# Interleaving the down projection of one tile with the up projection of the next in a hybrid decoder layer

## The chip, the cores and the metric

One Trainium2 chip; the program runs on 8 cores at once, one batch element per core, with no exchange between cores. A time is the device time in microseconds (us) of the slowest core. In the profile PE is TensorE (matmul), PEld its weight loads, DVE is VectorE, ACT is ScalarE, POOL is GpSimd, SP is SyncE.

## The reference

For one core, x is 4096 positions by 1024 channels.

```python
proj = h @ w_in                                   # 1024 -> 2304
qa, ka, va, qb, kb, vb = ...                      # two mixers
oa = rms_norm(mixer_a(qa, ka, va, sinks_a), norm_a_g)
ob = rms_norm(mixer_b(qb, kb, vb), norm_b_g)
mix = jnp.concatenate([oa, ob], axis=-1) @ w_o
h = layer_norm(ALPHA * h + mix, ln1_g, ln1_b)
u = causal_dwconv(h @ w_up, conv_w, conv_b)       # 1024 -> 2*2816, 3 taps over positions
gate, val = u[..., :D_FF], u[..., D_FF:]
ff = (jax.nn.gelu(gate) * val) @ w_down           # 2816 -> 1024
h = layer_norm(ALPHA * h + ff, ln2_g, ln2_b)
```

## The kernel before

All activations are held transposed, channels on partitions. The kernel has three stages with a barrier after the first and the second.

**Stage A** (0 to about 380 us) makes proj for 8 tiles of 512 positions. `w_in` is loaded as bf16 in three column thirds (`t_win[c // 6]`), x tile by tile into two buffers `xb`; the same POOL queue copies `w_up`, `w_down` and `w_o` from f32 to bf16 copies in DRAM. Each tile is 144 matmuls.

**Stage B** (to about 1131 us) is the attention of both mixers. The change leaves it alone.

**Stage C** (the rest) walks over the 8 tiles again. A tile has four parts, each a list of units (closures that emit instructions), and the order in which units are emitted is the order on every engine's queue, since each engine executes its own list in order:

- `F_units(t)`, 20 units: a load (16 DMAs on SP), `u_rsq` (8 squares on ACT), `u_rmm` (8 matmuls, then Ln and Exp on ACT), `u_rn` (8 DVE operations), `u_wo` 0 to 7 (8 matmuls each, one DVE eviction into `x32`), and the first LayerNorm: two units of 8 ACT copies and squares, `u_mm` (16 matmuls against ones), `u_stats` (ACT Copy, Square, Ln, Exp with a table load, two DVE operations) and four `u_norm` units (4 DVE operations on `tmpA`, then 4 ACT operations that write `h1` and `h1b`).
- 22 up units `u_up(j)`: 16 matmuls into a gate bank and a value bank of PSUM, two ACT Identity operations (tap 2 and bias) into `yg`, `yv`, four long DVE operations (taps 1 and 0), for t > 0 four short ones and for all but the last tile two copies for the halo `uh`, then Gelu on ACT and the product into `gT[:, j, :]` on POOL. All of `yg` goes ACT, DVE, ACT, POOL.
- 8 down units `u_down(m)`, emitted in pairs (44 matmuls over all of `gT`, then two DVE evictions into `h1`), with weights `wd` in four buffers loaded from POOL's queue.
- `L2_units(t)`, 9 units: the second LayerNorm on `h1` (like the first, but with 2 ACT operations in each norm unit) and the store (8 DMAs on POOL).

There is one `gT`, so a tile runs its 22 up units, then its 8 down units. The main list of a tile is these 30 positions; the units of `L2_units(t - 1)` follow positions 0 to 8, those of `F_units(t + 1)` follow positions 8 to 28:

```python
L2pos = [0, 1, 2, 3, 4, 5, 6, 7, 8]
Fpos = [8, 9, 10, 12, 13, 14, 15, 16, 17, 18, 19, 20, 21, 22, ..., 28]
```

So the second LayerNorm, the RMS norm and `u_wo` stand among the up units, and the first LayerNorm from its second unit of squares on stands among the down units. Up units rotate over five PSUM banks (2 to 6), down units too; banks 0 and 1 belong to `F_units` and `L2_units`.

Helpers make most lines of the profile: L194 is a DMA, L198 a matmul, L207 an activation, L211 `tensor_tensor`, L216 `scalar_tensor_tensor`, L225 a DVE copy.

Of the kernel before, what the change touches and what calls it, by code (L numbers as in the profile page):

```python
# [15 lines left out]
TT = 512  # L16
# [148 lines left out]
def build_nc(upto="C", debug=False):  # L165
# [64 lines left out]
    with ExitStack() as es0:  # L230
        def sb(es, name, shape, dt):
            return es.enter_context(nc.sbuf_tensor("sb_" + name, shape, dt))
# [29 lines left out]
        with ExitStack() as esA:  # L262
            w_in_bf = sb(esA, "w_in_bf", [128, 8, 2304], BF16)
            xb = [sb(esA, f"xb{i}", [128, 8, TT], BF16) for i in range(2)]
            pj = [sb(esA, f"pj{i}", [128, 18, TT], BF16) for i in range(2)]
            t_win = [Tok() for _ in range(8)]
            t_xb = [Tok(), Tok()]
            t_pj = [Tok(), Tok()]
            dma("pool", xb[0][:], xT_v[:, :, 0:TT], "xb0", writes=[t_xb[0]])
            for g3 in range(3):  # L270
                dma("pool", w_in_bf[:, :, g3 * 768:(g3 + 1) * 768], w_in_v[:, :, g3 * 768:(g3 + 1) * 768],
                    f"win{g3}", writes=[t_win[g3]])
            dma("pool", xb[1][:], xT_v[:, :, TT:2 * TT], "xb1", writes=[t_xb[1]])
            for tti in range(NTT):
                b = tti % 2
                if 1 <= tti and tti + 1 < NTT:
                    nb_ = (tti + 1) % 2
                    dma("pool", xb[nb_][:], xT_v[:, :, (tti + 1) * TT:(tti + 2) * TT], f"xb{nb_}", writes=[t_xb[nb_]])
                dma("pool", wup_d[:, tti, :], w_up_v[:, tti, :], "wupc", writes=[t_wup[tti]])
                dma("pool", wdn_d[:, tti, :, :], w_down_v[:, :, tti * 128:(tti + 1) * 128], "wdnc", writes=[t_wdn])  # L280
                if tti == 0:
                    dma("pool", wo_d, w_o_v, "woc", writes=[t_wod])
                for c0 in range(0, 18, 2):
                    for kc in range(8):
                        for c in (c0, c0 + 1):
                            bk = c % 4
                            mm(banks[bk][:, :], w_in_bf[:, kc, c * 128:(c + 1) * 128], xb[b][:, kc, :],
                               kc == 0, kc == 7, reads=[t_win[c // 6], t_xb[b]], writes=[tbk[bk]])
                    for c in (c0, c0 + 1):
                        bk = c % 4  # L290
                        cp("act" if c % 2 == 0 else "dve", pj[b][:, c, :], banks[bk][:, :],
                           reads=[tbk[bk]], writes=[t_pj[b]])
                dma("sp", projT_v[:, :, tti * TT:(tti + 1) * TT], pj[b][:], f"pj{b}",
                    reads=[t_pj[b]], writes=t_proj)
# [162 lines left out]
        with ExitStack() as esC:  # L457
          if upto == "C":
            wo_bf = sb(esC, "wo_bf", [128, 8, D], BF16)
            NWD = 4  # L460
            wd = [sb(esC, f"wd{i}", [128, NJ, 128], BF16) for i in range(NWD)]
            wu = [sb(esC, f"wu{i}", [128, 8, 512], BF16) for i in range(2)]
            at = sb(esC, "at", [128, 8, TT], BF16)
            sq = sb(esC, "sq", [128, 8, TT], BF16)
            x32 = sb(esC, "x32", [128, 8, TT], F32)
            h1 = [sb(esC, f"h1_{i}", [128, 8, TT], F32) for i in range(2)]
            h1b = [sb(esC, f"h1b_{i}", [128, 8, TT], BF16) for i in range(2)]
            gT = sb(esC, "gT", [128, NJ, TT], BF16)
            ygs = [sb(esC, f"yg{i}", [128, TT], F32) for i in range(2)]
            yvs = [sb(esC, f"yv{i}", [128, TT], F32) for i in range(2)]  # L470
            tmpA = [sb(esC, f"tmpA{i}", [128, TT], F32) for i in range(2)]
# [5 lines left out]
            t_at = [Tok() for _ in range(8)]  # L477
            t_sq = [Tok() for _ in range(8)]
            t_x32 = [Tok() for _ in range(8)]
            t_h1 = [[Tok() for _ in range(8)] for _ in range(2)]  # L480
            t_h1b = [[Tok() for _ in range(8)] for _ in range(2)]
            t_gT = [Tok() for _ in range(NJ)]
            t_ygs, t_yvs = [Tok(), Tok()], [Tok(), Tok()]
            t_tmpA = [Tok(), Tok()]
            t_stA = [Tok() for _ in range(4)]
# [77 lines left out]

            def F_units(t):
                hb = t % 2
                tsl = slice(t * TT, (t + 1) * TT)
                units = []

# [29 lines left out]
                def u_wo(m):  # L598
                    def f():
                        bk = m % 2  # L600
                        for kc in range(8):
# [3 lines left out]
                            reads=[t_x32[m], tbk[bk]], writes=[t_x32[m]])  # L605
                    return f
                units += [u_wo(m) for m in range(8)]
                units += ln_units(x32, t_x32, C_L1G, C_L1B, h1[hb], t_h1[hb], h1b[hb], t_h1b[hb],
                                  lambda m: at[:, m, :], t_at, lambda m: sq[:, m, :], t_sq,
                                  stA, t_stA, tmpA, t_tmpA, 0, 1)  # L610
                return units

            def G_units(t):
                hb = t % 2
                units = []

                def u_up(j):
                    def f():
# [6 lines left out]
                        hv = []  # L625
                        for kc in range(8):
                            for half in range(2):
                                bk = 2 + ((2 * j + half) % 5)
                                mm(banks[bk][:, :], wu[cur][:, kc, woff + half * 128:woff + half * 128 + 128],
                                   h1b[hb][:, kc, :], kc == 0, kc == 7, reads=[t_wu[cur], t_h1b[hb][kc]], writes=[tbk[bk]])  # L630
                        for half, (ybuf, t_y) in enumerate(((yg, t_yg), (yv, t_yv))):
                            bk = 2 + ((2 * j + half) % 5)
                            cc = j + half * NJ
                            w0, w1, w2 = (col(C_CW + cc * 3 + kk) for kk in range(3))
                            hv.append((ybuf, t_y, bk, cc, w0, w1, w2))
# [18 lines left out]
                                cp("dve", uh[:, cc, :], banks[bk][:, TT - 2:TT], reads=[tbk[bk]], writes=[t_uh[cc]])  # L654
                        act(yg[:], yg[:], AF.Gelu_apprx_tanh, reads=[t_yg], writes=[t_yg])
                        tt_("pool", gT[:, j, :], yg[:], yv[:], ALU.mult, reads=[t_yg, t_yv], writes=[t_gT[j]])
                        if j == NJ - 6:
                            wd_issue_upto(t * 8 + 1)
                    return f
                units += [u_up(j) for j in range(NJ)]  # L660

                def u_down(m):
                    def f():
                        if m % 2 == 1:
                            return
                        k = t * 8 + m
                        wd_issue_upto(k + 3)
                        for j in range(NJ):
                            for mm_ in (m, m + 1):
                                kk = t * 8 + mm_  # L670
                                mm(banks[2 + (mm_ % 5)][:, :], wd[kk % NWD][:, j, :], gT[:, j, :], j == 0, j == NJ - 1,
                                   reads=[t_wd[kk % NWD], t_gT[j]], writes=[tbk[2 + (mm_ % 5)]])
                        for mm_ in (m, m + 1):
                            bk = 2 + (mm_ % 5)
                            stt("dve", h1[hb][:, mm_, :], h1[hb][:, mm_, :], ALPHA, banks[bk][:, :], ALU.mult, ALU.add,
                                reads=[t_h1[hb][mm_], tbk[bk]], writes=[t_h1[hb][mm_]])
                    return f
                units += [u_down(m) for m in range(8)]
                return units

            def L2_units(t):
                hb = t % 2
                tsl = slice(t * TT, (t + 1) * TT)
                units = ln_units(h1[hb], t_h1[hb], C_L2G, C_L2B, h1[hb], t_h1[hb], None, None,
                                 lambda m: at[:, m, :], t_at, lambda m: sq[:, m, :], t_sq,
                                 stA, t_stA, tmpA, t_tmpA, 0, 1)

                def u_store():
                    for m in range(8):
                        dma("pool", yT_v[:, m, tsl], h1[hb][:, m, :], f"out{m}", reads=[t_h1[hb][m]])  # L690
                units.append(u_store)
                return units

            for u in F_units(0):
                u()
            for t in range(NTT):
                A = G_units(t)
                L2u = L2_units(t - 1) if t > 0 else []
                Fu = F_units(t + 1) if t + 1 < NTT else []
                L2pos = [0, 1, 2, 3, 4, 5, 6, 7, 8]  # L700
                Fpos = [8, 9, 10, 12, 13, 14, 15, 16, 17, 18, 19, 20, 21, 22, 23, 24, 25, 26, 27, 28]
                assert len(L2u) in (0, len(L2pos)) and len(Fu) in (0, len(Fpos))
                sched = sorted([(p_, 0, i, u) for i, (p_, u) in enumerate(zip(L2pos, L2u))] +
                               [(p_, 1, i, u) for i, (p_, u) in enumerate(zip(Fpos, Fu))], key=lambda x: x[:3])
                si = 0
                for ai, a in enumerate(A):
                    a()
                    while si < len(sched) and sched[si][0] <= ai:
                        sched[si][3]()
                        si += 1  # L710
                while si < len(sched):
                    sched[si][3]()
                    si += 1
            for u in L2_units(NTT - 1):
                u()

          P.op("sp", None, deps=list(P.lane_last.values()))
          P.op("pool", None, deps=list(P.lane_last.values()))
          P.emit()
# [72 lines left out]
```

How the kernel before makes its waits and increments, by code:

```python
            def run(e, engine):  # L127
                waited = {}
                for o in self.ops[e]:
                    for d in o.deps:
                        s, v = d.signal
                        k = id(s)
                        if waited.get(k, 0) < v:
                            engine.wait_ge(s, v)
                            waited[k] = v
                    if o.fn is None:
                        continue
                    inst = o.fn(engine)
                    if o.is_dma:
                        inst.then_inc(o.signal[0], 16)
                    elif o.needed:
                        inst.then_inc(o.signal[0], 1)
```

## Time and profile before

| | us |
|---|---|
| median of 2 runs | 2808.4 (2786.68 to 2830.11) |
| the profiled execution | 2777.5 |
| its slowest core's span | 2776.0 |
| spans of the 8 cores | 2748.1 to 2776.0 |
| busy in that span: PE, DVE, ACT, POOL | 2007.5, 1431.8, 1240.3, 342.6 |
| PEld busy | 894.4 |

All rows are of the slowest core, core 2. A busy time is a union: matmuls overlap, so a single matmul of 512 columns has a duration of about 0.38 us while a stream of them advances by about 0.22 us each. The granted clock (PEclk) is a share of 2.4 GHz; 0.5 of it is 1.2 GHz.

### The profile page before, as it was taken

What the parts mean: (1) busy time and instruction counts of PE and PEld (TensorE: products, weight loads), DVE (VectorE), ACT (ScalarE), POOL (GpSimd) and SP (SyncE); (2) the same over time, 40 slices, a digit from 0 to 9 for tenths busy, and PEclk for the clock granted to TensorE, in tenths of its full rate; (3) what the DMA queues carried; (4) which work ended last, traced back from release to release, by engine and by line L of the source; (5) the groups of instructions that cost most, each with busy time, mean ns of one, the idle gap of its engine ahead of it and who ended that gap; (6) DMA issues with size and microseconds to landing.
All of it is one profiled execution on the core that took longest, in us unless ns stands there. A gap on an engine that the chain in (4) does not pass through costs nothing.

```text
span 2776.0 us, 35205 instructions; the slowest of 8 cores (2748.1 to 2776.0 us)
## 1 busy us (share of the span) xinstructions
PE 2007.5 (72%) x10099; PEld 894.4 (32%) x10224; DVE 1431.8 (52%) x3032; ACT 1240.3 (45%) x1894; POOL 342.6 (12%) x348
## 2 busy tenths in 40 slices
PE   5588645648686869378868869759759769679576
PEld 2233213324343434123323324324324224224232
DVE  1011015656565656356367466466575565565572
ACT  1011006765555454454554454543544544544542
POOL 1000010000000000012122122122122122121131
PEclk9799767768585766689989979889889889889898
DMA  9999971021101000333243243243243244243132
GB/s 129 148 139 141 132 164 44 31 77 46 61 2 62 1 16 1 121 111 123 99 152 103 87 137 118 81 139 107 88 137 124 67 137 130 75 137 129 61 106 93
DMA packets 184505, 267.68 MB, mean 96 GB/s; under 512 B 29184, under 2 KB 157312, under 8 KB 179840
## 3 DMA queue, kind: packets, MB, share of 16 engines
q1 hardware_dynamic: 132544, 165.81, 19.3%
q0 software_dynamic: 51776, 99.63, 18.2%
q8 instruction: 90, 1.47, 0.2%
q14 instruction: 95, 0.78, 0.1%
HBM read 258.06 MB, written 63.44 MB: 116 GB/s over the span
## 4 chain that ended last, share of the span: by engine, by line
PE 50%; ACT 19%; issue 13%; DVE 10%; DMA 5%; another core or an unknown queue 2%; ACTq 0%; POOL 0%; DVEq 0%; SPq 0%; POOLq 0%
PE pall L198 49%; ACT sb_sq L207 3%; ACT sb_yg L207 3%; DVE sb_tmpA L211 3%; ACT sb_yv L207 3%; ACT sb_at L207 2%; ACT sb_rec L207 2%; DVE sb_yg L216 2%; DMA sb_xb<-xT 2%; ACT sb_lnl L207 2%; PE bt L368 2%; DVE sb_yv L216 1%; DMA sb_epair<-etab 1%; ACT sb_h L207 1%
## 5 line engine op out<-in xcount | busy, mean ns | idle before, releaser
L198 PE MATMUL pall<-sb_h1b,sb_wu 128*128 128x512 bf16 x2758 | 714.8, 414 | 238.6 <-DVE sb_uh L225 167.8
L198 PEld LDWEIGHTS pall<-sb_h1b,sb_wu 128*128 128x128 bf16 x2816 | 288.7, 105 | 653.0 <-issue 395.5
L211 POOL TENSOR_TENSOR sb_gT<-sb_yg,sb_yv 128x512 bf16<-128x512 f32 x176 | 236.7, 1345 | 1847.4 <-ACT sb_yg L207 1487.0
L216 DVE SCALAR_TENSOR_TENSOR sb_yg<-pall,sb_cst,sb_yg 128x511 f32<-128x511 f32 x352 | 261.9, 744 | 377.8 <-ACT sb_yg L207 363.4
L207 ACT ACTIVATE sb_pt<-pall 128x512 bf16<-128x512 f32 (+1 forms) x512 | 279.8, 560 | 323.7 <-PE pall L198 318.8
L198 PE MATMUL pall<-sb_xb,sb_w_in_bf 128*128 128x512 bf16 x1129 | 260.6, 391 | 110.6 <-DMA sb_xb<-xT 81.0
L198 PE MATMUL pall<-sb_gT,sb_wd 128*128 128x512 bf16 x1381 | 308.6, 382 | 5.8 <-DVE sb_yg L216 2.0
L207 ACT ACTIVATE sb_yg<-sb_yg 128x512 f32<-128x512 f32 x176 | 110.8, 629 | 442.8 <-DVE sb_yg L216 439.5
L216 DVE SCALAR_TENSOR_TENSOR sb_yv<-pall,sb_cst,sb_yv 128x511 f32<-128x511 f32 x352 | 260.3, 740 | 0.0
L198 PE MATMUL pall<-sb_pt,sb_vaug 128*128 128x128 bf16 x1872 | 222.6, 246 | 4.0 <-DVE sb_pt L211 3.1
L225 DVE CAST sb_pj<-pall 128x512 bf16<-128x512 f32 x72 | 49.8, 692 | 319.9 <-PE pall L198 308.3
L368 PE MATMUL bt<-sb_ident,sb_vT 128*128 128x128 bf16 x512 | 56.3, 276 | 209.8 <-DVE sb_vaug L225 179.4
L198 PEld LDWEIGHTS pall<-sb_xb,sb_w_in_bf 128*128 128x128 bf16 x1152 | 115.3, 100 | 255.4 <-issue 128.2
L198 PEld LDWEIGHTS pall<-sb_gT,sb_wd 128*128 128x128 bf16 x1408 | 138.5, 98 | 173.8 <-issue 10.3
L198 PE MATMUL pall<-sb_qT,sb_kT 64*128 64x256 bf16 (+1 forms) x1024 | 194.1, 382 | 0.0
L207 ACT ACTIVATE sb_pj<-pall 128x512 bf16<-128x512 f32 x72 | 43.0, 597 | 324.0 <-PE pall L198 312.0
L211 DVE TENSOR_TENSOR sb_acc<-pall,sb_acc 128x256 f32<-128x256 f32 x256 | 147.8, 610 | 40.3 <-PE pall L198 39.9
L207 ACT ACTIVATE sb_yg<-pall,sb_cst 128x512 f32<-128x512 f32 x176 | 135.1, 767 | 58.9 <-PE pall L198 54.3
L207 ACT ACTIVATE sb_h<-sb_tmpA,sb_cst 128x512 f32<-128x512 f32 x128 | 100.2, 806 | 135.2 <-DVE sb_tmpA L211 135.1
L198 PE MATMUL pall<-sb_at,sb_wo_bf 128*128 128x512 bf16 x502 | 136.5, 397 | 30.9 <-DVE sb_at L216 28.2
L198 PE MATMUL pall<-sb_epair,sb_ident 128*128 128x256 bf16 (+1 forms) x608 | 137.8, 317 | 23.4 <-DMA sb_epair<-etab 13.1
L198 PEld LDWEIGHTS pall<-sb_pt,sb_vaug 128*128 128x128 bf16 x1872 | 120.5, 105 | 104.6 <-issue 77.2
(57 smaller groups left out, 1923.6 us busy)
## 6 DMA issues: line engine op xcount, KB each, us to landing
sb_wu<-wup_d SPq DMA_DIRECT2D x88, 1024.0 KB, 5.7
sb_wd<-wdn_d POOLq DMA_DIRECT2D x64, 704.0 KB, 5.6
projT_d<-sb_pj SPq DMA_DIRECT2D x8, 2304.0 KB, 42.4
sb_x<-xT SPq DMA_DIRECT2D x64, 256.0 KB, 6.0
yT<-sb_h POOLq DMA_DIRECT2D x64, 256.0 KB, 3.3
wup_d<-w_up POOLq DMA_DIRECT2D x8, 1408.0 KB, 65.6
sb_xb<-xT POOLq DMA_DIRECT2D x8, 1024.0 KB, 53.8
sb_qT<-projT_d SPq DMA_DIRECT2D x8, 1024.0 KB, 8.6
```

The costliest lines, as they stand in the source:

```text
L198: e.matmul(o, lhsT=l, rhs=r, start=s, stop=t), reads, writes)
L207: return e.activation(out=o, in_=i, func=fn, **kw)
L211: return P.op(eng, lambda e, o=out, a=in0, b=in1, p=op: e.tensor_tensor(out=o, in0=a, in1=b, op=p), reads, writes)
L216: e.scalar_tensor_tensor(out=o, in0=a, scalar=s, in1=b, op0=p0, op1=p1), reads, writes)
L225: return P.op(eng, lambda e, o=out, i=in_: e.tensor_copy(out=o, in_=i), reads, writes)
L368: a=vT[ki][:, st:st + r * 127 + 1:r]: e.transpose(o, a, ident[:]),
```

## The change

Down units of tile t - 1 are placed among the up units of tile t: of 30 positions, the down units take 2, 5, 9, 13, 16, 20, 24 and 27. For that `gT` is doubled (`gTs`), `h1` has three buffers, `wd` has two in place of four, up units rotate over four banks (2 to 5), and a down unit is single (22 matmuls) and always uses bank 6. `F_units(t + 1)` is emitted one unit per position, from the start of the tile or after the LayerNorm units that precede it; `L2_units(t - 1)` starts at position 27 and runs over into the next tile. From tile 2 on this puts the last six units of `L2_units` at positions 0 to 5, `F_units` at 6 to 25, and the first three units of the next `L2_units` at 27 to 29. Tile 0 has only up units, and the down units of tile 7 stand alone at the end. In stage A, `w_in` is loaded in eight row blocks of 128 in place of three column thirds.

```diff
-            for g3 in range(3):
-                dma("pool", w_in_bf[:, :, g3 * 768:(g3 + 1) * 768], w_in_v[:, :, g3 * 768:(g3 + 1) * 768],
-                    f"win{g3}", writes=[t_win[g3]])
+            for kc in range(8):
+                dma("pool", w_in_bf[:, kc, :], w_in_v[:, kc, :], f"win{kc}", writes=[t_win[kc]])
...
-                               kc == 0, kc == 7, reads=[t_win[c // 6], t_xb[b]], writes=[tbk[bk]])
+                               kc == 0, kc == 7, reads=[t_win[kc], t_xb[b]], writes=[tbk[bk]])
...
-            NWD = 4
+            NWD = 2
...
-            h1 = [sb(esC, f"h1_{i}", [128, 8, TT], F32) for i in range(2)]
+            h1 = [sb(esC, f"h1_{i}", [128, 8, TT], F32) for i in range(3)]
...
-            gT = sb(esC, "gT", [128, NJ, TT], BF16)
+            gTs = [sb(esC, f"gT{i}", [128, NJ, TT], BF16) for i in range(2)]
...
-                                bk = 2 + ((2 * j + half) % 5)
+                                bk = 2 + ((2 * j + half) % 4)
...
-                        if j == NJ - 6:
-                            wd_issue_upto(t * 8 + 1)
...
                 def u_down(m):
                     def f():
-                        if m % 2 == 1:
-                            return
                         k = t * 8 + m
-                        wd_issue_upto(k + 3)
+                        wd_issue_upto(k + 1)
+                        b = k % NWD
+                        bk = 6
                         for j in range(NJ):
-                            for mm_ in (m, m + 1):
...
+                            mm(banks[bk][:, :], wd[b][:, j, :], gT[:, j, :], j == 0, j == NJ - 1,
+                               reads=[t_wd[b], t_gT[j]], writes=[tbk[bk]])
+                        stt("dve", h1[h3][:, m, :], h1[h3][:, m, :], ALPHA, banks[bk][:, :], ALU.mult, ALU.add,
+                            reads=[t_h1[h3][m], tbk[bk]], writes=[t_h1[h3][m]])
...
+            wd_issue_upto(0)
+            DPOS = [2, 5, 9, 13, 16, 20, 24, 27]
+            A = []
+            base = {}
+            for t in range(NTT + 1):
+                base[t] = len(A)
+                ups = up_units(t) if t < NTT else []
+                downs = down_units(t - 1) if t >= 1 else []
+                if ups and downs:
+                    ui = di = 0
+                    for k in range(30):
+                        if di < 8 and k == DPOS[di]:
+                            A.append(downs[di]); di += 1
+                        else:
+                            A.append(ups[ui]); ui += 1
+                else:
+                    A += ups + downs
+            Bs = []
+            pos_floor = 0
+            for t in range(NTT + 1):
+                if t + 1 < NTT:
+                    fu = F_units(t + 1)
+                    p0 = max(base[t], pos_floor)
+                    for i, u in enumerate(fu):
+                        Bs.append((p0 + i, u))
+                    pos_floor = p0 + len(fu)
+                if t >= 1:
+                    lu = L2_units(t - 1)
+                    p0 = max(base[t] + (27 if t < NTT else 7), pos_floor)
+                    for i, u in enumerate(lu):
+                        Bs.append((p0 + i, u))
+                    pos_floor = p0 + len(lu)
+            bi = 0
+            for ai, a in enumerate(A):
+                a()
+                while bi < len(Bs) and Bs[bi][0] <= ai:
+                    Bs[bi][1]()
+                    bi += 1
...
```

## Rows read from the trace of the kernel before

**Rows 1.** Windows: us, busy us (x) of PE, PEld, DVE, ACT, POOL; PEclk, DMA, GB/s

```profile
0.00:380.00 380.00, 260.59 (x1129) 115.29 (x1152) 50.17 (x76) 44.50 (x74) 26.47 (x34) 0.89 1.01 136
...
1966.00:2048.00 82.00, 49.23 (x177) 18.84 (x178) 50.16 (x118) 41.24 (x63) 16.37 (x15) 0.83 0.35 110
...
1917.00:1966.00 49.00, 45.12 (x205) 20.14 (x207) 20.54 (x38) 24.98 (x40) 6.76 (x10) 1.00 0.40 140
```

**Rows 2.** Waits in stage C: us in total, times, longest

```profile
ACT sb_yg L207 <- DVE sb_yg L216: 439.5, 153, 7.9
DVE sb_yg L216 <- ACT sb_yg L207: 363.4, 152, 6.8
```

**Rows 3.** ACT timeline, tile 4: first activation of up units (start, us, operation)

```profile
1978.47 0.76 ACT L207 ACTIVATE sb_yg<-pall,sb_cst 128x512 f32<-128x512 f32 x1
...
1987.36 0.76 ACT L207 ACTIVATE sb_yg<-pall,sb_cst 128x512 f32<-128x512 f32 x1
...
1994.62 0.78 ACT L207 ACTIVATE sb_yg<-pall,sb_cst 128x512 f32<-128x512 f32 x1 [2.44 <-PE pall L198]
...
2003.96 0.76 ACT L207 ACTIVATE sb_yg<-pall,sb_cst 128x512 f32<-128x512 f32 x1
...
2011.86 0.76 ACT L207 ACTIVATE sb_yg<-pall,sb_cst 128x512 f32<-128x512 f32 x1
...
2020.82 0.76 ACT L207 ACTIVATE sb_yg<-pall,sb_cst 128x512 f32<-128x512 f32 x1
...
2038.71 0.76 ACT L207 ACTIVATE sb_yg<-pall,sb_cst 128x512 f32<-128x512 f32 x1
...
2043.45 0.76 ACT L207 ACTIVATE sb_yg<-pall,sb_cst 128x512 f32<-128x512 f32 x1
...
2052.34 0.76 ACT L207 ACTIVATE sb_yg<-pall,sb_cst 128x512 f32<-128x512 f32 x1
...
2061.09 0.76 ACT L207 ACTIVATE sb_yg<-pall,sb_cst 128x512 f32<-128x512 f32 x1
```

**Rows 4.** DVE timeline: u_rn; PE timeline: two u_wo units one up unit apart

```profile
1870.05 6.40 DVE L216 SCALAR_TENSOR_TENSOR sb_at<-sb_at,sb_cst,sb_stA 128x512 bf16<-128x512 bf16 x8
...
1881.24 1.89 PE L198 MATMUL pall<-sb_at,sb_wo_bf 128*128 128x512 bf16 x8
...
1886.42 1.89 PE L198 MATMUL pall<-sb_at,sb_wo_bf 128*128 128x512 bf16 x8
```

**Rows 5.** PE timeline: the first pair of down units of tile 3

```profile
1917.50 9.66 PE L198 MATMUL pall<-sb_gT,sb_wd 128*128 128x512 bf16 x43
```

**Rows 6.** DVE timeline: a norm unit's operations; groups: the h1b activations of a tile

```profile
2016.34 1.28 DVE L211 TENSOR_TENSOR sb_tmpA<-sb_h,sb_stA 128x512 f32<-128x512 f32 x2
2017.54 2.36 DVE L211 TENSOR_TENSOR sb_tmpA<-sb_tmpA,sb_stA 128x512 f32<-128x512 f32 x2
...
L207 ACT ACTIVATE sb_h1b<-sb_tmpA,sb_cst 128x512 bf16<-128x512 f32 x9 | 7.2, 798 | 0.0
```

**Rows 7.** ACT timeline: up units of tile 0, starts of tiles 1, 2, 7

```profile
1205.15 0.78 ACT L207 ACTIVATE sb_yg<-pall,sb_cst 128x512 f32<-128x512 f32 x1 [0.83 <-PE pall L198]
...
1214.51 0.76 ACT L207 ACTIVATE sb_yg<-pall,sb_cst 128x512 f32<-128x512 f32 x1
...
1218.13 0.76 ACT L207 ACTIVATE sb_yg<-pall,sb_cst 128x512 f32<-128x512 f32 x1
...
1361.53 0.78 ACT L207 ACTIVATE sb_yg<-pall,sb_cst 128x512 f32<-128x512 f32 x1 [0.68 <-PE pall L198]
...
1563.87 0.78 ACT L207 ACTIVATE sb_yg<-pall,sb_cst 128x512 f32<-128x512 f32 x1 [0.67 <-remote]
...
2574.38 0.78 ACT L207 ACTIVATE sb_yg<-pall,sb_cst 128x512 f32<-128x512 f32 x1 [0.67 <-PE pall L198]
```

**Rows 8.** DVE timeline: the evictions of the last pair of down units

```profile
2747.74 1.28 DVE L216 SCALAR_TENSOR_TENSOR sb_h<-sb_h,pall 128x512 f32<-128x512 f32 x2 [8.21 <-PE pall L198]
```

**Rows 9.** PE timeline of stage A: the third tile's matmuls and their wait

```profile
126.71 33.34 PE L198 MATMUL pall<-sb_xb,sb_w_in_bf 128*128 128x512 bf16 x141 [33.65 <-DMA sb_xb<-xT]
```

More of the change, by code:

```diff
@@ L479, in build_nc @@
             t_x32 = [Tok() for _ in range(8)]
-            t_h1 = [[Tok() for _ in range(8)] for _ in range(2)]
+            t_h1 = [[Tok() for _ in range(8)] for _ in range(3)]
             t_h1b = [[Tok() for _ in range(8)] for _ in range(2)]
-            t_gT = [Tok() for _ in range(NJ)]
+            t_gTs = [[Tok() for _ in range(NJ)] for _ in range(2)]
             t_ygs, t_yvs = [Tok(), Tok()], [Tok(), Tok()]
@@ L565, in F_units @@
                 hb = t % 2
+                h3 = t % 3
                 tsl = slice(t * TT, (t + 1) * TT)
@@ L607, in F_units @@
                 units += [u_wo(m) for m in range(8)]
-                units += ln_units(x32, t_x32, C_L1G, C_L1B, h1[hb], t_h1[hb], h1b[hb], t_h1b[hb],
+                units += ln_units(x32, t_x32, C_L1G, C_L1B, h1[h3], t_h1[h3], h1b[hb], t_h1b[hb],
                                   lambda m: at[:, m, :], t_at, lambda m: sq[:, m, :], t_sq,
@@ L611, in F_units, with up_units @@
                 return units
-            def G_units(t):
+            def up_units(t):
                 hb = t % 2
+                gT, t_gT = gTs[t % 2], t_gTs[t % 2]
                 units = []
@@ L631, in f @@
                         for half, (ybuf, t_y) in enumerate(((yg, t_yg), (yv, t_yv))):
-                            bk = 2 + ((2 * j + half) % 5)
+                            bk = 2 + ((2 * j + half) % 4)
                             cc = j + half * NJ
@@ L656, in f, with down_units @@
                         tt_("pool", gT[:, j, :], yg[:], yv[:], ALU.mult, reads=[t_yg, t_yv], writes=[t_gT[j]])
-                        if j == NJ - 6:
-                            wd_issue_upto(t * 8 + 1)
                     return f
                 units += [u_up(j) for j in range(NJ)]
+                return units
+            def down_units(t):
+                h3 = t % 3
+                gT, t_gT = gTs[t % 2], t_gTs[t % 2]
+                units = []
                 def u_down(m):
                     def f():
-                        if m % 2 == 1:
-                            return
                         k = t * 8 + m
-                        wd_issue_upto(k + 3)
+                        wd_issue_upto(k + 1)
+                        b = k % NWD
+                        bk = 6
                         for j in range(NJ):
-                            for mm_ in (m, m + 1):
[L670 to L676, printed above, removed]
+                            mm(banks[bk][:, :], wd[b][:, j, :], gT[:, j, :], j == 0, j == NJ - 1,
+                               reads=[t_wd[b], t_gT[j]], writes=[tbk[bk]])
+                        stt("dve", h1[h3][:, m, :], h1[h3][:, m, :], ALPHA, banks[bk][:, :], ALU.mult, ALU.add,
+                            reads=[t_h1[h3][m], tbk[bk]], writes=[t_h1[h3][m]])
                     return f
@@ L681, in L2_units @@
             def L2_units(t):
-                hb = t % 2
+                hb = t % 3
                 tsl = slice(t * TT, (t + 1) * TT)
@@ L695, in build_nc @@
                 u()
[L696 to L713, printed above, removed]
@@ L714, in build_nc @@
-            for u in L2_units(NTT - 1):
-                u()
+            wd_issue_upto(0)
[15 more added lines that the diff above has]
+                    A += ups + downs
@@ L717, in build_nc @@
+            bi = 0
[4 more added lines that the diff above has]
+                    bi += 1
+            while bi < len(Bs):
+                Bs[bi][1]()
+                bi += 1
           P.op("sp", None, deps=list(P.lane_last.values()))
```

## The prediction

> **What bounds the kernel now.** I read the windows by stage first, then the waits of stage C, then one tile's ACT, DVE and PE timelines. The windows [rows 1] show stage A with a DMA share of 1.01: it lasts as long as its transfers. They also show that a tile of stage C has two regimes. In the first half of the up units (1966 to 2048) PE is busy 49 us of 82, DVE 50 and ACT 41: no engine is full, and PE's granted clock is 0.83. In the stretch with the down units (1917 to 1966) PE is busy 45 us of 49 at clock 1.00. What holds the up units is in the waits [rows 2]: ACT waits 439.5 us for DVE's `yg`, and DVE waits 363.4 us for ACT's `yg`. They wait for each other. ACT writes `yg` and `yv`, DVE adds the taps, ACT's Gelu stands next in ACT's queue and waits, and only then may ACT begin the next unit. I call the time from one up unit's first activation to the next one's a cycle. A cycle with nothing else in it is 2043.45 - 2038.71 = 4.74 us [rows 3], while its 16 matmuls need about 3.45 us (two thirds of the 5.18 us in which PE does one up unit and one `u_wo`, 24 matmuls [rows 4]; so a `u_wo` is 1.73).
>
> So the stretch to fill is PE's idle time among the up units. But any LayerNorm work emitted between two up units stands in the same ACT and DVE queues and lengthens the cycle. Prices from [rows 3], in order of time: a cycle with a unit of squares 8.89 (+4.15), the next one, in which PE must wait for the squares before its 16 statistics matmuls, 7.26, with `u_stats` 9.34 (+4.60), with the first norm unit 7.90 (Gelu's table load included), with a later one 8.96 (+4.22), with `u_rsq` 8.89, with `u_rmm` 8.75. `u_rn` holds DVE for 6.3 us [rows 4], so its cycle is 4.74 + 6.3 = 11.0.
>
> **The change, part by part.** The unit of account is one steady tile, from its first up unit to the next tile's. Now: (2574.38 - 1563.87) / 5 = 202.1 us for tiles 2 to 6 [rows 7]. After the change I go through the 30 positions with the prices above.
>
> The down unit itself is 9.66 / 2 = 4.8 us of PE [rows 5]. Before, eight of them and the first LayerNorm shared about 50 us. Now the down units move under the up cycles, and the LayerNorm units that they covered (a unit of squares, the statistics, `u_stats`, four norm units) move into the ACT and DVE chain. A norm unit of the first LayerNorm has two more ACT operations of 0.80 [rows 6], so 8.96 + 1.6 = 10.56, the first one 7.90 + 1.6 = 9.5.
>
> In order of up units: 0 with `u_stats` 9.34. Unit 1, a norm unit, a down unit, a norm unit: 7.90 + 3.2 (the second norm's DVE work overlaps the first's ACT work, which saves 1 of 4.22) = 11.1. Units 2 and 3 with norms, 17.92; the down unit between 3 and 4 is covered, since PE needs 3.45 + 4.8 = 8.25 and the cycle is 8.96. Unit 4 plain (the store and the load are DMA issues), 4.74. Unit 5 with `u_rsq` 8.89, unit 6 with `u_rmm` 8.75 (its down unit hides under the next), unit 7 with `u_rn` 11.0. Units 8 to 12 carry seven `u_wo` and two down units: PE sets them. Three cycles of 5.18 and two of 3.45 + 1.73 + 4.8 + 1.73 = 11.7: 38.9. Unit 13 with squares 8.89. Unit 14 with squares and then the statistics matmuls before PE may do unit 15: 8.89 + 7.26 = 16.15; the down unit there is done early, because its inputs are ready, and fills nothing of that wait. Unit 15 with `u_stats` 9.34, unit 16 first norm 9.5, unit 17 norm, down, norm 10.56 + 4.4 = 15.0, unit 18 norm 10.56, units 19 and 20 with the squares of the second LayerNorm 17.78 (a down unit covered), unit 21 with the statistics 7.26. The sum is 205.2 us against 202.1: +3.1 for each of five tiles, +15 together. Both sides of the trade are about 50 us.
>
> Tile 0: it has no down units to cover the LayerNorm. Its plain cycle is 1218.13 - 1214.51 = 3.62, as there are no halo operations. 22 x 3.62 = 79.6; `u_rsq` 4.15, `u_rmm` 4.0, `u_rn` 6.3, seven `u_wo` at 5.18 - 3.62 each 10.9, squares 8.3, the wait for statistics 7.26 - 3.62 = 3.6, `u_stats` 4.6, norms 22.2, and 3.4 as an estimate for a slower first cycle and a table load: 147, against 1361.53 - 1205.15 = 156.4 now [rows 7]: -9. Tile 1 lacks `u_stats` and norms of a second LayerNorm at its start, 4.60 + 6.36 + 8.44 = 19.4 less than a steady tile: 186, against 202.3 now: -16.
>
> Tile 7 and the tail: the norms at the start 38.4, fifteen plain cycles 71.1, two with squares 17.8. Five down units stand among plain cycles: PE cannot start an up unit before the bank pair of the one before the last is freed, about 4.6 into a cycle, so 4.6 + 3.45 + 4.8 + 3.45 = 16.3 overruns the two plain cycles and the 4.74 before by 2.1: 10.5 together. Then eight down units alone: the first ends about 8.3 after the last up unit's cycle begins (16 statistics matmuls 3.5, then 4.8), seven more cost 4.8 and a turn of the single bank through DVE (its eviction is half of 1.28 [rows 8], with two semaphores 1.1), 41.3. The two `wd` buffers cost about 3 more once (an estimate), because the issue of the second stands in POOL's queue behind the last products of `gT`. From the last down unit's eviction to the end 2776.0 - 2747.74 = 28.3, as now. Sum 218.7, against 2776.0 - 2574.38 = 201.6: +17.
>
> Waits added: DVE's eviction of a down unit waits for PE, and behind it stand the next norm's operations and the next unit's taps. In the table PE is ahead there by more than the 0.7 us of the eviction, except in units 8 to 12, where PE sets the pace anyway; price 0, at worst 3.45 for each of six down units per tile (21 us). The up units' four banks in place of five: the second matmul already had to wait for the unit before the last; price 0, at most a halo copy per cycle. `wd` is issued from POOL behind a product of `gT`, one down unit ahead, 10 us or more; price 0 in steady tiles.
>
> Stage A: the first pair of output blocks now needs all of `w_in`, so tile 0's matmuls may end some 20 us later. But the third tile's matmuls wait 33.65 us for `xb` [rows 9], which stands behind the copies in POOL's queue, and the DMA share is 1.01 [rows 1]: the 20 us are inside that wait. Price 0; bounds -5 (larger rows) and +20.
>
> One rule of the Trainium skill speaks against the move of the norms. In a norm unit among up units the second pair of DVE operations took 2.36 us where the first took 1.28 [rows 6]. The page "SBUF — State Buffer" (section Who interferes with whom) says that a DVE instruction with two SBUF inputs contends with a GpSimd instruction that reads SBUF; the trace agrees, if POOL's product into `gT` is that instruction. If the moved norms escaped it, the sum would be lower by about 1.07 x 4 x 6 = 26 us.
>
> **Sum.** -9 - 16 + 15 + 17 = +7 us on 2777.5: 2784. The median of the runs is 1.1% above the profiled execution, so 2815 on its scale.
>
> **Rivals.** *PE fills the gaps.* If PE gets far enough ahead that the 11.7 us cycles and the waits for statistics vanish, a steady tile is the ACT and DVE chain alone: 22 x 4.74 = 104.3, `u_stats` 9.2, `u_rsq` 4.15, `u_rmm` 4.0, `u_rn` 6.3, squares 16.6, norms 15.8 and 22.2: 182.6. That is 20 below now, 23 below my sum, in five tiles and most of it in tile 1: 2784 - 135 = 2650, or 2680 on the median's scale. For it: PE is idle 33 of 82 us [rows 1]. Against it: the seven `u_wo` and two down units are adjacent, and the matmuls of a LayerNorm stand directly behind its squares. The page "Perfetto Trace Analysis" (Identifying Performance Opportunities, Optimization Strategy) says that interleaving regimes with different busiest engines may help; this rival is what that rule gives here. Half of it would be 2748.
>
> *Half clock* (slower). PE's granted clock is 0.83 among the up units and 1.00 in the down block [rows 1]. A down unit at 1.2 GHz takes 9.6, an up unit 6.9; up, down, up is then 23 us, more than the 17.9 of two norm cycles, by 5 us. It decides as soon as the clock falls near the six down units outside units 8 to 12. If half of those are hit, it is +15 per tile in six tiles, 2874, or 2906 on the median's scale. For it: short up units with waits around them. Against it: the added matmuls shorten the gaps.
>
> *Nothing of the step arrives*: the table with PE behind in the remaining cycles, +21 in six tiles; it lies beyond the last one, 2944.
>
> **How the numbers follow.** Two per cent of 2808 is 56 us, about what a measurement of this kernel tells from no change. My forecast, 2815, lies within it, with a chance of 0.57 for the band around it. PE filling the gaps 0.19, half clock 0.18, PE behind 0.06. Range 2715 to 2895: the lower end takes in more than half of the first rival, the upper end most of the second and stage A's +20. Faster by over 2% 0.19, within 0.57, slower 0.24.
>
> **What would show it.** Tiles of about 205 us from one first up unit to the next; the 11.7 us cycles at units 9 and 11 and 16 us at unit 14; down units of 4.8 us that no one waits for at units 3, 17 and 19; ACT and DVE still waiting for each other by some 400 us each; stage A ending near 380. A tile near 183 would say that PE was ahead; PEclk under 0.8 in the up units that the clock decided. The forecast fails if PE is further ahead or behind than the table has it.

## The result and the profile after

Both kernels were run side by side: before 2773.15 us (median of 37 runs), after 2759.14 us (median of 38). Some executions of either kernel are slower by some per cent, whatever the kernel, so the ratio is taken from the others alone: 0.996, with a 95% interval of 0.9944 to 0.9976. I had forecast +7 us on 2777.5, that is +0.25%. It is 0.4% faster; the change stays within 2%, but with the other sign.

The profiled execution of after took 2751.07 us. Its page, part 1 (busy time, share of the span, instructions):

```profile
span 2749.5 us, 35046 instructions; the slowest of 8 cores (2736.6 to 2749.5 us)
PE 1997.8 (73%) x10099; PEld 894.7 (33%) x10224; DVE 1436.8 (52%) x3032; ACT 1235.0 (45%) x1892; POOL 339.9 (12%) x353
```

The busy times are those of before to within 10 us, as they must be: the same work in another order. The windows of stage A and of one steady tile (tile 4) of after, columns as in [rows 1], and its waits in stage C, columns as in [rows 2]:

```profile
0.00:380.00 380.00, 262.80 (x1129) 114.42 (x1152) 50.06 (x76) 44.37 (x74) 39.35 (x49) 0.91 1.03 147
1926.15:2127.47 201.32, 156.08 (x621) 64.74 (x632) 122.12 (x280) 97.33 (x148) 37.68 (x38) 0.89 0.36 113
```

```profile
DVE sb_yg L216 <- ACT sb_yg L207: 426.2, 143, 11.5
ACT sb_yg L207 <- DVE sb_yg L216: 418.7, 155, 6.6
PE pall L198 <- DVE sb_uh L225: 159.8, 46, 8.8
ACT sb_yg L207 <- PE pall L198: 159.6, 51, 8.2
```

The tile still takes 201 us with PE busy in 156 of them. ACT and DVE wait for each other by 418.7 and 426.2 us, where before they did by 439.5 and 363.4 [rows 2]. The down units have moved, and the knot between ACT and DVE has not been touched.

The ACT timeline of tile 4 of after: first activations of up units 0, 3, 4, 6 to 10, 12, 14, 15, 21 and of the next tile's unit 0 (those between are left out):

```profile
1926.15 0.78 ACT L207 ACTIVATE sb_yg<-pall,sb_cst 128x512 f32<-128x512 f32 x1 [1.71 <-PE pall L198]
...
1956.19 0.76 ACT L207 ACTIVATE sb_yg<-pall,sb_cst 128x512 f32<-128x512 f32 x1
...
1965.14 0.76 ACT L207 ACTIVATE sb_yg<-pall,sb_cst 128x512 f32<-128x512 f32 x1
...
1978.77 0.76 ACT L207 ACTIVATE sb_yg<-pall,sb_cst 128x512 f32<-128x512 f32 x1
...
1987.52 0.78 ACT L207 ACTIVATE sb_yg<-pall,sb_cst 128x512 f32<-128x512 f32 x1
...
1996.80 0.76 ACT L207 ACTIVATE sb_yg<-pall,sb_cst 128x512 f32<-128x512 f32 x1
...
2001.53 0.76 ACT L207 ACTIVATE sb_yg<-pall,sb_cst 128x512 f32<-128x512 f32 x1
...
2012.56 0.78 ACT L207 ACTIVATE sb_yg<-pall,sb_cst 128x512 f32<-128x512 f32 x1 [6.19 <-PE pall L198]
...
2029.39 0.78 ACT L207 ACTIVATE sb_yg<-pall,sb_cst 128x512 f32<-128x512 f32 x1 [6.81 <-PE pall L198]
...
2043.48 0.76 ACT L207 ACTIVATE sb_yg<-pall,sb_cst 128x512 f32<-128x512 f32 x1
...
2059.08 0.78 ACT L207 ACTIVATE sb_yg<-pall,sb_cst 128x512 f32<-128x512 f32 x1 [6.62 <-PE pall L198]
...
2120.88 0.76 ACT L207 ACTIVATE sb_yg<-pall,sb_cst 128x512 f32<-128x512 f32 x1
...
2127.47 0.78 ACT L207 ACTIVATE sb_yg<-pall,sb_cst 128x512 f32<-128x512 f32 x1 [1.77 <-PE pall L198]
```

The differences are the cycles of my table. All 22 in order: 9.34, 11.38, 9.32, 8.95, 4.74, 8.89, 8.75, 9.28, 4.73, 11.03, 5.18, 11.65, 5.18, 8.91, 15.60, 9.34, 9.36, 14.90, 10.43, 8.88, 8.89, 6.59; sum 201.3. The table had 205.2. ACT's rows name PE by over 6 us at three places, where PE sets the pace: at the ends of units 9 and 11, and of unit 14 after the wait for the statistics. The next longest is the 1.7 us at the start of a tile.

By parts, from the same kind of rows:

| | before | forecast | after |
|---|---|---|---|
| tile 0 | 156.4 | 147 | 149.05 |
| tile 1 | 202.3 | 186 | 187.64 |
| tiles 2 to 6, each | 202.1 | 205.2 | 201.3 |
| tile 7 and tail | 201.6 | 218.7 | 219.2 |

From tile 0's first activation to the end that is -7.3 - 14.7 - 3.8 + 17.6 = -8.2 us. The spans of the two profiled executions differ by 26.5; the other 18 us lie ahead of tile 0's first activation. There the cores scatter: stage A ended between 356.9 and 380.9 us by core before and between 353.8 and 365.6 after. As a mean of the eight cores stage C lasted 1638.4 us before and 1631.2 after, so 7 us is what the change gave in stage C.

### The profile page after: what moved, and what is told of

It is laid out like the page before. It is cut to its first block, busy times and chain, and to the rows that moved or that the text cites. A ratio compares the mean times of both kernels' runs of the same rounds, so it can differ in the third digit from the quotient of the medians.

```text
span 2749.5 us, 35046 instructions; the slowest of 8 cores (2736.6 to 2749.5 us)
## 1 busy us (share of the span) xinstructions
PE 1997.8 (73%) x10099; PEld 894.7 (33%) x10224; DVE 1436.8 (52%) x3032; ACT 1235.0 (45%) x1892; POOL 339.9 (12%) x353
## 4 chain that ended last, share of the span: by engine, by line
PE 46%; ACT 19%; issue 13%; DVE 10%; DMA 10%; POOL 1%; ACTq 0%; DVEq 0%; SPq 0%; POOLq 0%
PE pall L198 44%; DMA sb_xb<-xT 5%; ACT sb_yg L207 3%; ACT sb_sq L207 3%; ACT sb_yv L207 3%; DVE sb_tmpA L211 2%; ACT sb_rec L207 2%; ACT sb_at L207 2%; DVE sb_yg L216 2%; ACT sb_h L207 2%; PE bt L367 2%; ACT sb_lnl L207 2%; DVE sb_yv L216 2%; DMA sb_w_in_bf<-w_in 1%; ACT sb_stA L207 1%
## 5 line engine op out<-in xcount | busy, mean ns | idle before, releaser
L198 PE MATMUL pall<-sb_h1b,sb_wu 128*128 128x512 bf16 x2764 | 684.1, 403 | 181.5 <-DVE sb_uh L225 159.8
L216 DVE SCALAR_TENSOR_TENSOR sb_yg<-pall,sb_cst,sb_yg 128x511 f32<-128x511 f32 x352 | 261.9, 744 | 472.9 <-ACT sb_yg L207 426.2
L198 PE MATMUL pall<-sb_gT,sb_wd 128*128 128x512 bf16 x1379 | 331.7, 396 | 70.3 <-DMA sb_wd<-wdn_d 24.8
L207 ACT ACTIVATE sb_yg<-sb_yg 128x512 f32<-128x512 f32 x176 | 110.8, 630 | 418.9 <-DVE sb_yg L216 418.7
L207 ACT ACTIVATE sb_h<-sb_tmpA,sb_cst 128x512 f32<-128x512 f32 x128 | 100.1, 806 | 139.4 <-DVE sb_tmpA L211 139.3
L198 PEld LDWEIGHTS pall<-sb_pt,sb_vaug 128*128 128x128 bf16 x1872 | 120.9, 106 | 104.6 <-issue 77.8
```

What stands on the lines that cost most here:

```text
L198: e.matmul(o, lhsT=l, rhs=r, start=s, stop=t), reads, writes)
L207: return e.activation(out=o, in_=i, func=fn, **kw)
L216: e.scalar_tensor_tensor(out=o, in0=a, scalar=s, in1=b, op0=p0, op1=p1), reads, writes)
```

## The experiments

**Stage A alone, and the rest alone.** Is the gain from the row blocks of `w_in`?

```diff
 e1, in before:
-            for g3 in range(3):
-                dma("pool", w_in_bf[:, :, g3 * 768:(g3 + 1) * 768], ..., f"win{g3}", writes=[t_win[g3]])
+            for kc in range(8):
+                dma("pool", w_in_bf[:, kc, :], w_in_v[:, kc, :], f"win{kc}", writes=[t_win[kc]])
 e2, in after: the same, undone
```

> The kernel before with stage A's change alone: w_in in eight row blocks, the rest untouched. Theory (stage A gives part of the gain): its end comes some 9 us earlier, as the mean of the eight cores shows in the changed kernel (359 against 369 us), so 0.997 of the kernel before, and stage C stays at 1638 us. Rival (the difference of stage A between the two profiles is only the scatter of transfers from one execution to the next): the same time as before, within 0.1%.

> The changed kernel with stage A put back to three column thirds, so stage C's change alone. Theory: stage C at 1631 us against 1638, so 0.997 of the kernel before. Rival (stage A gave nothing and all of the 0.4% is stage C's): 0.996 as the whole change.

Measured: e1 0.9993 (0.9976 to 1.0009); e2 0.9987 (0.9972 to 1.0002), with tiles of 150.9, 186.3, 202.7, 201.4, 201.4, 201.3 and 201.55 us and a stage C of 1631.5 us as a mean of the cores, the same 7 us below before. So the row blocks are worth nothing that e1 could measure, as the prediction had it: in after the first tile of stage A does end later (77.8 us against 61.9 on the cores shown), but the third tile's wait for `xb`, 33.65 us in [rows 9], has shrunk to 11.03 in the PE timeline of after:

```profile
120.04 8.62 PE L198 MATMUL pall<-sb_xb,sb_w_in_bf 128*128 128x512 bf16 x31 [11.03 <-DMA sb_xb<-xT]
```

The 9 us that e1's theory rested on are scatter: as a mean of the cores stage A ended at 355.0 us in the profile of e1 (row blocks) and at 357.2 in that of e2 (column thirds), where before had 368.6 and after 359.3. How the 0.4% of after splits between 0.9987 for e2 and the rest is not settled: the intervals are 0.15% wide on either side, and stage A scatters by core by more than that.

**Is PE's time in the down units worth anything?** In e7 each down unit does only its first and last of 22 matmuls; most of the down projection is left out, and the rest stands as in after. 8 x 20 matmuls at 9.66 / 44 = 0.22 us each [rows 5], 35 us of PE, go from each tile.

```diff
-                        for j in range(NJ):
+                        for j in (0, NJ - 1):
```

> The changed kernel with each down unit cut to its first and its last matmul; 20 of its 22 are left out, so the down projection is not computed, while its evictions, waits and weight transfers stay. Theory: in a steady tile only the two down units among u_wo are on the path, so it falls by about 2 x 4.3 us to 193, and the tail by 8 x 4.3; 0.96 to 0.965 of the kernel before. Rival (PE's time or clock sets more of the tile): below 185 us, under 0.95.

Measured: the five runs took 2682.26 to 2758.83 us; all that follows is read from the profiled one, 2690.15. Of its slowest core, a window over tile 4 and the waits of stage C:

```profile
1906.98:2101.47 194.49, 130.80 (x474) 50.43 (x472) 121.83 (x280) 97.62 (x148) 37.42 (x38) 0.83 0.38 117
```

```profile
ACT sb_yg L207 <- DVE sb_yg L216: 418.6, 155, 6.6
DVE sb_yg L216 <- ACT sb_yg L207: 414.3, 143, 12.0
```

PE's busy time in the tile fell from 156.08 to 130.80 us, by 25 and not by 35, in part because what is left runs slower: the granted clock over the tile is 0.83 where after had 0.89. The tile fell from 201.3 to 194.5. Two cycles lose 8.0 us, those of units 9 and 11 among the `u_wo`, which went from 11.03 and 11.65 to 7.33 and 7.34; small losses elsewhere take 1.2 back. The two waits stayed where they were, at 418.6 and 414.3. So 25 us of PE's time in a tile are worth 7, and outside those two units the steady tile does not wait for the matmuls of the down units. Tile 7 with the tail fell by 21 us (219.2 to 198.0) where 34 were expected: there PE now waits up to 6.7 us for `wd`.

**Cutting the knot.** In e3 (in after) and e4 (in before) Gelu and the product of up unit j are issued after the first two activations of unit j + 1, so that ACT does not stand at Gelu while DVE adds the taps.

```diff
+            pend = []
...
+                        if pend:
+                            pend.pop(0)()
...
-                        act(yg[:], yg[:], AF.Gelu_apprx_tanh, reads=[t_yg], writes=[t_yg])
-                        tt_("pool", gT[:, j, :], yg[:], yv[:], ALU.mult, reads=[t_yg, t_yv], writes=[t_gT[j]])
+                        def fin(yg=yg, yv=yv, t_yg=t_yg, t_yv=t_yv):
+                            act(yg[:], yg[:], AF.Gelu_apprx_tanh, reads=[t_yg], writes=[t_yg])
+                            tt_("pool", gT[:, j, :], yg[:], yv[:], ALU.mult, reads=[t_yg, t_yv], writes=[t_gT[j]])
+                        pend.append(fin)
+                        if j == NJ - 1:
+                            pend.pop(0)()
```

> The changed kernel with Gelu and the product of up unit j issued after the two first activations of unit j + 1, so ACT no longer stands still for DVE's taps. Theory (the chain from ACT to DVE and back to ACT sets the tile, and the down units only lie under it): a plain up cycle falls from 4.74 to about 3.65 us, the pace of DVE and PE, steady tiles from 201 to between 160 and 180 us, the whole to 0.90 to 0.94. Rival (TensorE's matmuls, bank turns or half clock set the tile once the down units are among the up units): tiles stay above 195 us, 0.98 or more.

> The same edit in the kernel before. Theory: the up cycles shorten as well, but the stretch of about 50 us with the down units and the first LayerNorm stays, so tiles of 180 to 190 us and 0.93 to 0.96, less of a gain than in the changed kernel: interleaving pays only when the chain is out of the way. Rival (the interleaving is worth nothing at all): the same gain here as in the changed kernel.

Measured: e3 0.9389 (0.9371 to 0.9406), e4 0.9495 (0.9469 to 0.952). A plain cycle is now 3.51 us (4.74 in [rows 3]), a steady tile 177 to 178 in e3 and 180 to 184 in e4. One tile's window of e3, and its waits in stage C:

```profile
1851.33:2029.12 177.79, 148.47 (x621) 63.48 (x632) 119.20 (x280) 95.88 (x149) 36.27 (x39) 0.93 0.41 128
```

```profile
ACT sb_yg L207 <- PE pall L198: 354.0, 83, 16.9
DVE sb_yg L216 <- ACT sb_yg L207: 301.3, 129, 7.0
ACT sb_h L207 <- DVE sb_tmpA L211: 229.3, 64, 9.0
ACT sb_yg L207 <- DVE sb_yg L216: 16.9, 8, 2.3
```

ACT's wait for DVE's `yg` fell from 418.7 us to 16.9, and with the same units in the same order the tile lost 23.5 us. What is late next shows in the same rows: PE (354.0), and ACT's wait for the norm's `tmpA` (229.3 where after had 139.3), the same knot in the norm units.

**Moving the down units.** e5 (in after) and e6 (in e3) take the down units away from the `u_wo`; e9 does so in tiles 2 to 6 alone.

```diff
-            DPOS = [2, 5, 9, 13, 16, 20, 24, 27]
+            DPOS = [1, 4, 7, 20, 22, 24, 26, 28]
 e9: DPOS2 holds the new positions, and
+                    dp = DPOS2 if 2 <= t <= 6 else DPOS
```

> The changed kernel with the eight down units at positions 1, 4, 7, 20, 22, 24, 26 and 28, so none stands among the u_wo units. Theory (a down unit is free where the cycle from ACT to DVE and back has slack, and costs its whole PE time only in the stretch that u_wo makes PE-bound): the two cycles of 11.7 us become 5.18, the norm cycles grow little, steady tiles from 201 to about 192 us, 0.98 of the kernel before. Rival (the place does not matter, as the down units lie under the chain everywhere): tiles stay at 201 us, 0.996.

> The late Gelu and the down units away from u_wo together. Theory: the gains add as long as PE has idle time in the norm cycles: tiles from 177 to about 168 us, 0.92 to 0.93 of the kernel before. Rival (with the chain cut, PE is the bound wherever the down units stand): 177 us again, 0.939.

> The changed kernel with the other positions for the down units (1, 4, 7, 20, 22, 24, 26, 28) in tiles 2 to 6 alone; tiles 1 and 7 keep those of the change. Theory: tiles 2 to 6 at 193 us as when all tiles had them, tile 1 at 187 and the last at 217 as in the changed kernel, so about 40 us less than the changed kernel: 0.98 of the kernel before. Rival (what the five tiles gain is lost again elsewhere, as it was then): 0.99.

Measured: e5 0.9928 (0.9903 to 0.9953). Its steady tiles took 192 to 194 us, since all `u_wo` cycles were 5.18, but tile 1 went from 187.6 to 198.0 and tile 7 with the tail from 219.2 to 240: there the LayerNorms that cover the new positions are missing, which I had not counted. e6 0.9369 (0.9344 to 0.9394), steady tiles 173 to 177 where 168 was hoped for; tile 1 took 177 (e3: 170), and PE now waited 35.6 us for `wd` (e3: 12.8). e9 kept the gain and left the loss: 0.9839 (0.9773 to 0.9905), steady tiles 192 to 195.6, tile 1 186.6, tile 7 and tail 216 to 220.

**The tail.** In e8 (in e6) the last tile's eight down units rotate over five banks, so that none waits for the eviction of the one before.

```diff
-                        bk = 6
+                        bk = 6 if t < NTT - 1 else 2 + (m % 5)
```

> The late Gelu and the down units away from u_wo, and in the last tile, where no up units follow, the down units rotate over five PSUM banks in place of one. Theory: each of seven turns of the single bank, about 1.1 us of PE idle, goes: 6 to 8 us less than without it, 0.003. Rival (the weight loads with two buffers hold the tail): no difference.

Measured: 0.9371 (0.9343 to 0.9398) against 0.9369 for e6, so nothing. The PE timelines of the tail, first of after (as in e6 there), then of e8:

```profile
2698.91 4.91 PE L198 MATMUL pall<-sb_gT,sb_wd 128*128 128x512 bf16 x22 [1.01 <-DVE sb_h L216]
...
2718.72 4.91 PE L198 MATMUL pall<-sb_gT,sb_wd 128*128 128x512 bf16 x22 [3.07 <-DMA sb_wd<-wdn_d]
```

```profile
2519.00 11.34 PE L198 MATMUL pall<-sb_gT,sb_wd 128*128 128x512 bf16 x44 [4.10 <-DMA sb_wd<-wdn_d]
2530.83 9.66 PE L198 MATMUL pall<-sb_gT,sb_wd 128*128 128x512 bf16 x44 [0.48 <-DMA sb_wd<-wdn_d]
...
2555.14 7.58 PE L198 MATMUL pall<-sb_gT,sb_wd 128*128 128x512 bf16 x22 [3.46 <-DMA sb_wd<-wdn_d]
```

Of five waits for the bank (1.01 each, on DVE's eviction) one of 0.91 is left, and short waits for `wd` have come in their place; tile 7 with the tail took 207.0 to 210.4 us by core in e6 and 206.6 to 209.9 in e8, about half a microsecond less and not 6 to 8. The last down unit of e8 took 7.58 us at a granted clock of 0.64. The last `wd` is late in both: in POOL's queue it stands behind the stores of the tile before, and in after it is issued at 2711.64, behind eight stores that begin at 2704.88.

**Cutting both knots, and then all together.** e10 (in e3) also issues the ACT half of a norm unit one up unit later; e11 adds the positions of e9 and the banks of e8. e12 makes both cuts in the order of before, with the down units in their block.

```diff
+            npend = []
+            def nflush():
+                while npend:
+                    npend.pop(0)()
...
-                        for m in range(m0, m0 + 2):
-                            tb = m % 2
-                            act(dst32[:, m, :], tmp[tb][:], AF.Identity, ...)
+                        def fin():
+                            for m in range(m0, m0 + 2):
+                                tb = m % 2
+                                act(dst32[:, m, :], tmp[tb][:], AF.Identity, ...)
...
+                        npend.append(fin)
```

> The changed kernel with the late Gelu, and the ACT half of every norm unit also issued one up unit later, so that ACT no longer waits for DVE's norm operations either. Theory (waits from ACT to DVE and back, not an engine's work, are what is left): norm cycles fall from 8 to 10 us to 6 or 7, tiles from 177 to between 155 and 165 us, 0.90 to 0.915 of the kernel before. Rival (with Gelu late PE is the bound, 148 us busy of 178): 173 us or more, 0.93.

> Late Gelu, late norm halves, the other down positions in tiles 2 to 6, and five banks in the last tile. Theory: PE has little idle time left and its 136 to 148 us are the floor of a tile; 150 to 160 us, 0.89 to 0.905. Rival (down units without u_wo between them wait for their weights, with two buffers): as without the other positions, 0.91.

> The kernel before, its own order of units, with the late Gelu and the late norm halves. Theory: the norm cycles of the second LayerNorm shorten by 2 to 3 us each, but the stretch of about 50 us with the down units stays, so tiles of 172 to 176 us and about 0.93 of the kernel before; interleaving with the same two edits gave 0.9116, so it is worth about 2% once the chain is cut. Rival (the chain was all, interleaving adds nothing): 0.91 here too.

Measured: e10 0.9116 (0.906 to 0.9173), steady tiles 166 to 168 on the slowest core but for one (last section), where 155 to 165 were expected; e11 0.8977 (0.8899 to 0.9055), steady tiles 158 to 160, the best version; e12 0.9369 (0.9353 to 0.9386), tiles 177 to 181 (172 to 176 were expected) with the down block still 50.2 us. A steady tile of e11 on core 0:

```profile
1781.00:1941.29 160.29, 144.10 (x621) 62.43 (x633) 120.25 (x280) 96.12 (x148) 37.59 (x40) 0.96 0.45 142
```

PE is busy 144 of 160 us: nearly full at last. With the knots cut, the interleaving is worth 0.9116 / 0.9369 = 0.973, and 0.958 with the better positions. With them intact it was worth 0.4%, and with Gelu alone late 0.9389 / 0.9495 = 0.989. e10, e11 and e12 are compared here by their ratios to before, not run beside each other.

## Why the prediction was wrong

**The step that failed is one term of the sum**: "five steady tiles +15", that is 205.2 us for each where 201.3 were measured. It came to -4, 19 us away, more than the whole of my sum (+7). The path was right and its size was not: 3.9 us are 2% of a tile, and a table no better than that could not tell the sign of +7. The other terms held within about 2 us each: tile 0, tile 1, tile 7 with its tail, and 0 for stage A (e1). For two of them this is luck in part. Tile 1 was worked out as a steady tile less 19.4, and should have shared the steady tile's error. In the tail the first down unit ended 1.5 us sooner than forecast and the end came 2.4 sooner, but the seven down units between took 48.5 us for 44.3, with two waits for `wd` (4.38 and 3.07) where I had put one of 3.

**Where the 3.9 us lie.** 2.9 of them are in units 7 to 9 (27.9 forecast, 25.0 measured). I priced `u_rn` at the 6.3 us of before [rows 4], put on top of a plain cycle, and put PE's pace of 5.18 on unit 8. In each of tiles 2 to 6 of after `u_rn` takes 5.39. The DVE and ACT timelines of after show it for tile 4, with the first tap and the Gelu of unit 7; the POOL timeline of before has the product that stood in the middle of the 6.40, and its ACT timeline the end of that cycle:

```profile
1986.42 5.39 DVE L216 SCALAR_TENSOR_TENSOR sb_at<-sb_at,sb_cst,sb_stA 128x512 bf16<-128x512 bf16 x8 [1.41 <-ACT sb_stA L207]
...
1991.72 0.74 DVE L216 SCALAR_TENSOR_TENSOR sb_yg<-pall,sb_cst,sb_yg 128x511 f32<-128x511 f32 x1
...
1994.97 1.28 ACT L207 ACT_TABLE_LOAD   x1 [6.00 <-DVE sb_yg L216]
```

```profile
1870.93 1.66 POOL L211 TENSOR_TENSOR sb_gT<-sb_yg,sb_yv 128x512 bf16<-128x512 f32 x1 [3.76 <-DVE sb_at L216]
...
1881.35 0.78 ACT L207 ACTIVATE sb_yg<-pall,sb_cst 128x512 f32<-128x512 f32 x1 [1.09 <-PE pall L198]
```

Before, DVE took 6.40 us and the product 1.66; after, the product (1.27 us) ends at 1985.07, ahead of `u_rn`, and neither is held. The page "SBUF — State Buffer" of the Trainium skill (Who interferes with whom) says that such a pair contends; I had used it for the norms and not looked at `u_rn`, which stood in my own rows with the collision inside. In tiles 0 and 1 of after `u_rn` still takes 6.38 and 6.40, and there a product runs beside it. So it is in all 14 traces on all cores: of 896 `u_rn`, the 328 with no product beside them took 5.4 us, all but one of the 528 with one product 6.4, and the 40 with two 7.3. No run moved the product alone, so the cause is inferred; but the longer time comes with a product, and only with one.

That is 1.0 us. Unit 7 lost 1.7 (9.28 for 11.0), because the way in which I added `u_rn` failed too: the first tap came 4.2 us after the first activation (1987.52 to 1991.72), 3.3 later than the 0.9 of a plain cycle, and not 6.3 later. `u_rn` began 1.1 us before that activation, and my sum took the 0.9 twice. Gelu's table load (1.28), which I had left out there, took some of it back. In before the same cycle was 11.07 us long (1870.28 to 1881.35), near my 11.0, but 1.09 of that was a wait for PE.

The rest of the 2.9, units 8 and 9, is PE's: it comes out of unit 7 further ahead than I had it, and unit 8's matmuls (1992.17) end a microsecond before ACT comes at 1996.80, as the PE timeline of after shows. Its first line is the down unit between up units 3 and 4, which the rivals below need:

```profile
1950.51 7.69 PE L198 MATMUL pall<-sb_gT,sb_wd 128*128 128x512 bf16 x22 [6.87 <-DMA sb_wd<-wdn_d]
...
1979.22 4.91 PE L198 MATMUL pall<-sb_gT,sb_wd 128*128 128x512 bf16 x21
...
1992.17 3.62 PE L198 MATMUL pall<-sb_h1b,sb_wu 128*128 128x512 bf16 x16
...
2048.96 0.59 PE L198 MATMUL pall<-sb_at,sb_ones 128*128 128x512 bf16 x1 [5.26 <-ACT sb_at L207]
```

The other 1.0 us is in unit 14 (15.60 for 16.15), unit 21 (6.59 for 7.26) and small errors of both signs in the norms.

**What was right.** The bound: ACT and DVE waiting for each other. I had expected some 400 us each and it was 418.7 and 426.2; e7 shows that PE's work is not what the tile waits for, and e3 that this wait is. The trade was right too: the cycle with the down block (50.4 us in tile 4 of before, 45.7 more than a plain one) leaves, and what enters the chain is about as long: the first LayerNorm, units 14 to 18, 35.9 us more than five plain cycles, and the two down units among the `u_wo`, 12.3. The 11.7 us cycles at units 9 and 11 came as 11.03 and 11.65, and e7 shows that in a steady tile the matmuls of the down units cost something only there; in e5 and e9, which move them away, the cost goes. The wait of some 16 us at unit 14 came as 15.60.

**The rivals.** *PE fills the gaps* gave 182.6 us for a tile and 201.3 was measured. The page "Perfetto Trace Analysis" of the Trainium skill (Identifying Performance Opportunities, Optimization Strategy) says that interleaving regimes with different busiest engines may help; here it did by 0.4%, and by 2.7% and more in e10 and e11, after the wait that left the engines idle had been cut. *Half clock* came for one down unit of a steady tile, and cost nothing there. The one between units 3 and 4 waited 6.87 us for `wd`, which I had priced at 0, and then took 7.69 us at a granted clock of 0.63, where the one at 1979.22 took 4.91 at 1.00. Unit 4 still came 8.95 us after unit 3 (1956.19 to 1965.14), with no wait for PE in ACT's row; over tiles 2 to 6 of all eight cores this cycle is 8.95 to 8.97 us, whether that down unit took 4.91 us or 7.80. Half clock came also after the wait for the statistics, as at 2048.96, where the granted clock is 0.50 (1.2 GHz) and a single matmul takes 0.59 us for 0.38, but within a wait that I had already priced. *PE behind* did not come either: in tile 4 ACT waits over 6 us for PE's `pall` at three places, units 10, 12 and 15, which are the three that the table has.

**Still open.** Which part of the 0.4% is not stage C's 7 us, and whether a run that moves the product alone would give back `u_rn`'s 1.0 us.

## What to carry to other kernels

Before work is moved under a stretch in which no engine is full, find out what that stretch waits for: when two engines wait for each other in their own queue order, it is that order which must change, and work moved in is either free or lengthens the chain. A quick test is to leave out most of the moved work (e7): if the time hardly moves, it was never the bound. Cut the chain first (a later issue of the last step of each unit), then interleave: here the interleaving went from 0.4% to 2.7%, and to 4.2% with better positions. And a price taken from a row of before holds the collisions of its place; look at what ran beside it before carrying it to another.

## What the runs showed of the hardware

In e10, one tile on cores 4 and 5 took 180.3 and 180.8 us where their other steady tiles took 166 to 170. The windows of cores 4, 5 and 6 in the same stretch, and core 5's PE timeline in it:

```profile
2020.00:2075.00 55.00, 55.00 (x211) 22.78 (x210) 23.86 (x59) 19.34 (x33) 7.43 (x7) 0.81 0.23 77
...
2020.00:2075.00 55.00, 54.76 (x209) 22.58 (x208) 31.39 (x75) 13.27 (x20) 8.68 (x8) 0.81 0.27 84
...
2020.00:2075.00 55.00, 53.08 (x242) 23.96 (x245) 30.98 (x79) 22.61 (x39) 9.67 (x10) 1.00 0.34 101
```

```profile
2029.68 4.38 PE L198 MATMUL pall<-sb_h1b,sb_wu 128*128 128x512 bf16 x16
...
2035.98 5.95 PE L198 MATMUL pall<-sb_gT,sb_wd 128*128 128x512 bf16 x22
```

Every stream is longer by the same share (4.38 for 3.62, 5.95 for 4.91: 1.21), so this is no mixture of 1.2 and 2.4 GHz but a level of its own, 0.81, while PE was busy without a gap. The page "TensorE: Matmul & The Clock Gate" of the Trainium skill (Seeing it yourself) names such a level, 13/16 = 0.8125, from a limit on peak current, and the trace agrees with the number. The page has it for a whole die; here cores 6 and 7 of the same die stood at 1.00 in the same stretch of their own spans, and no other core of the eight has the level anywhere in its span, so what this case shows is two cores of four. It costs 13 us in a tile that PE fills.
